# HGRN2 beside attention heads: half-masked copies, one step a round, and the gaps of the running sums on GpSimd

**Trace summary.** The page is one execution under the profiler, slowest core; times in us unless marked ns, Lnnn a source line. Parts: engine busy times, 40 slices in busy tenths (PEclk is TensorE's granted clock), DMA queues, the critical chain, the costliest instruction groups (busy, mean ns, idle before and its releaser), DMA issues.

```text
span 3608.3 us, 37132 instructions
## 1 busy us (share of the span) xinstructions
PE 3397.4 (94%) x15674; PEld 2720.6 (75%) x15674; DVE 1260.0 (35%) x2034; ACT 1128.3 (31%) x1552; POOL 1211.9 (34%) x292
## 2 busy tenths in 40 slices
PE   7997899999987999999998999999999989769999
PEld 5675688886755888888887788887888867658887
DVE  6337430315365422222124441224121253663122
ACT  3244431323243432322223332223222233433222
POOL 2220244443210344444443334443444332024442
PEclk9998899999987999999999999999999999879999
DMA  4110133332200232333323223333433323023332
GB/s 126 59 59 1 47 94 94 98 95 71 70 24 12 71 105 94 94 94 93 105 83 110 70 72 92 105 105 111 133 89 99 92 78 119 1 59 97 101 90 75
DMA packets 462492, 296.76 MB, mean 82 GB/s; under 512 B 14328, under 2 KB 454318, under 8 KB 462270
## 3 DMA queue, kind: packets, MB, share of 16 engines
q1 hardware_dynamic: 453808, 277.09, 26.4%
q10 hardware_dynamic: 8518, 17.30, 1.4%
HBM read 285.97 MB, written 8.39 MB: 82 GB/s over the span
## 4 chain that ended last, share of the span: by engine, by line
PE 86%; DVE 10%; ACT 3%; issue 1%; POOL 0%; DMA 0%; SPq 0%; DVEq 0%; ACTq 0%
PE bank L675 25%; PE bank L676 24%; PE bank L677 24%; PE bank L417 8%; PE bank L717 1%; PE bank L719 1%; PE bank L718 1%; DVE ta L1537 1%; DVE scr L2196 1%; DVE x L1135 1%; DVE ta L1133 1%; DVE qkv L2475 0%; DVE ta L2472 0%; ACT u L1988 0%; DVE tb L2473 0%
## 5 line engine op out<-in xcount | busy, mean ns | idle before, releaser
L606 POOL TENSOR_TENSOR wlo<-raw,whi 128x2048 fp32r<-128x2048 f32 (+3 forms) x277 | 1174.0, 4238 | 2305.6 <-ACT whi L581 2305.6
L675 PE MATMUL bank<-xh,whi 128*128 128x512 f32 x2304 | 917.3, 398 | 20.2 <-DVE xl L1159 15.3
L676 PE MATMUL bank<-xl,whi 128*128 128x512 f32 x2304 | 901.3, 391 | 0.0
L677 PE MATMUL bank<-xh,wlo 128*128 128x512 f32 x2304 | 900.9, 391 | 0.0
L581 ACT ACTIVATE whi<-raw 128x2048 fp32r<-128x2048 f32 (+3 forms) x279 | 491.4, 1761 | 565.7 <-PE bank L677 537.1
L675 PEld LDWEIGHTS bank<-xh,whi 128*128 128x128 f32 x2304 | 435.1, 189 | 137.0 <-issue 30.3
L677 PEld LDWEIGHTS bank<-xh,wlo 128*128 128x128 f32 x2304 | 434.9, 189 | 92.7
L676 PEld LDWEIGHTS bank<-xl,whi 128*128 128x128 f32 x2304 | 435.4, 189 | 87.5 <-issue 1.4
L675 PE MATMUL bank<-ah,whi 128*128 128x512 f32 x1216 | 474.1, 390 | 5.2 <-POOL wlo L606 5.2
L676 PE MATMUL bank<-al,whi 128*128 128x512 f32 x1216 | 473.7, 390 | 0.0
L677 PE MATMUL bank<-ah,wlo 128*128 128x512 f32 x1216 | 473.5, 389 | 0.0
(11 more groups left out here) (384 smaller groups left out, 3209.9 us busy)
## 6 DMA issues: line engine op xcount, KB each, us to landing
raw<-in_ffn_w_gate SPq DMA_DIRECT2D x85, 512.0 KB, 4.0
raw<-in_ffn_w_up SPq DMA_DIRECT2D x85, 512.0 KB, 5.3
raw<-in_w_up SPq DMA_DIRECT2D x64, 512.0 KB, 4.7
raw<-in_w_down SPq DMA_DIRECT2D x64, 512.0 KB, 5.0
raw<-in_w_in SPq DMA_DIRECT2D x56, 512.0 KB, 4.7
raw<-in_ffn_w_down SPq DMA_DIRECT2D x64, 384.0 KB, 4.1
raw<-in_ffn_w_down SPq DMA_DIRECT2D x64, 320.0 KB, 3.8
raw<-in_w_out SPq DMA_DIRECT2D x16, 512.0 KB, 4.2
```

The lines of the kernel that those rows point to most:

```text
L606: g.e.tensor_tensor(self.wlo[slot][:, 0:n], self.raw[slot][:, 0:n], self.whi[slot][:, 0:n].bitcast(F32), ALU.subtract).then_inc(self.lo_ma ...
L675: pe.e.matmul(bank, hi[:, at:at + P], xh, start=k == ks[0], stop=False)
L676: pe.e.matmul(bank, hi[:, at:at + P], xl, start=False, stop=False)
L677: last = pe.e.matmul(bank, lo[:, at:at + P], xh, start=False, stop=k == ks[-1])
```

**Old kernel.**

| what | before |
|---|---|
| time, median of 3 runs | 3610.74 us |
| the profiled execution's own time | 3609.81 us |
| its span | 3608.3 us |
| TensorE matmul busy | 3397.4 us (94%) |
| VectorE busy | 1260.0 us (35%) |
| ScalarE busy | 1128.3 us (31%) |
| GpSimd busy | 1211.9 us (34%) |
| chain that ended last: PE, DVE, ACT | 86%, 10%, 3% |

**Computes.**

```python
def hgrn2_chunkwise(q, logf, k, v):
    ...
    causal = jnp.tril(jnp.ones((L, L), dtype=bool))[..., None]
    def step(S, xs_c):
        qb, gb, kb, vb = xs_c
        Bc = jnp.cumsum(gb, axis=-2)
        diff = Bc[..., :, None, :] - Bc[..., None, :, :]
        decay = jnp.exp(jnp.where(causal, diff, NEG_BIG))
        A = jnp.einsum('bhtk,bhsk,bhtsk->bhts', qb, kb, decay)
        o = jnp.einsum('bhts,bhsv->bhtv', A, vb) + jnp.einsum('bhtk,bhkv->bhtv', qb * jnp.exp(Bc), S)
        BL = Bc[..., -1:, :]
        S_new = jnp.exp(BL[..., 0, :])[..., None] * S + jnp.einsum('bhsk,bhsv->bhkv', kb * jnp.exp(BL - Bc), vb)
        return S_new, o
...
def first_block(...):
    ...
        y_m = mlstm_mixer(...)
        y_a = diff_attention(...)
        y_h = hgrn2_mixer(hq, hf, hi, hg, lower_bounds[l], hgrn_norm_g[l])
        mix = jnp.concatenate([y_m, y_a, y_h], axis=-1).astype(x.dtype)
        x = x + jnp.einsum('bte,ed->btd', mix, w_out[l])
```

**Change tried.** The gaps of the running sums are made by GpSimd in a function of its own, placed in its program behind the low part of the first unit of the output projection. The masked copy takes only the columns of the odd half-blocks (the mask is cut in the same way, and is zero in the others). The helper that gave HGRN2 four steps in three rounds beside the heads is dropped: it has one step a round.

```diff
-def often(steps):
-
-    for i, _ in enumerate(steps):
-        if i % 4 != 1:
-            yield
...
+        self.h_g = self.new_signal("hgrn_gap")
...
-            r = cut(b[i])[:, :, 0, half - 1:half].to_broadcast([P, T // (2 * half), half])
-            v.wait_ge(done, done["z", l, i, n - 1] if n else done["b", l, i])
-            v.e.tensor_tensor(cut(dd[i])[:, :, 1, :], cut(b[i])[:, :, 1, :], r, ALU.subtract)
-            v.e.tensor_tensor(cut(dd[i])[:, :, 0, :], r, cut(b[i])[:, :, 0, :], ALU.subtract).then_inc(done.tick("gap", l, i, n), 1)
             yield
             yield
             v.wait_ge(a, a["decay", l, i, n])
...
                 for e in range(2):
-                    mask = self.level[:, n:n + 1, :].to_broadcast([P, NB, P])
+                    half = LEVELS[n]
+                    mask = self.level[:, n, :].rearrange("p (m h b) -> p m h b", h=2, b=half)[:, :, 1, :].unsqueeze(1).to_broadcast([P, NB, HD // half, half])
+                    asking = lambda t: t.rearrange("p (c m h b) -> p c m h b", c=NB, h=2, b=half)[:, :, :, 1, :]
                     v.wait_ge(pe, pe["level", l, i, n, e])
                     v.wait_ge(done, done["level", l, i, n - 1, e] if n else done["same", l, i, e])
-                    v.e.copy_predicated(blocks(at[i][e]), mask, blocks(both[e][:])).then_inc(done.tick("level", l, i, n, e), 1)
+                    v.e.copy_predicated(asking(at[i][e]), mask, asking(both[e][:])).then_inc(done.tick("level", l, i, n, e), 1)
                 yield
...
+    def pool_hgrn(self, l):
+        g, done, v = self.g, self.h_g, self.h_v
+        b, dd = self.hgrn_parts()[0:2]
+        for i in range(2):
+            for n, half in enumerate(LEVELS):
+                cut = lambda t: t.rearrange("p (m h b) -> p m h b", h=2, b=half)
+                r = cut(b[i])[:, :, 0, half - 1:half].to_broadcast([P, T // (2 * half), half])
+                g.wait_ge(v, v["z", l, i, n - 1] if n else v["b", l, i])
+                g.e.tensor_tensor(cut(dd[i])[:, :, 1, :], cut(b[i])[:, :, 1, :], r, ALU.subtract)
+                g.e.tensor_tensor(cut(dd[i])[:, :, 0, :], r, cut(b[i])[:, :, 0, :], ALU.subtract).then_inc(done.tick("gap", l, i, n), 1)
...
-            a.wait_ge(v, v["gap", l, i, n])
+            a.wait_ge(self.h_g, self.h_g["gap", l, i, n])
             a.e.activation(dd[i], dd[i], ACT.Exp).then_inc(done.tick("decay", l, i, n), 1)
...
-            yield from weave((other_heads(), 1), (often(line), 1))
+            yield from weave((other_heads(), 1), (line, 1))
...
+                if ph.name.startswith("in_ah") and j == 9:
+                    self.pool_hgrn(int(ph.name[5]))
```

**Outcome.** Change in run time: -1.0%.

The changed kernel takes 3573.36 us (median of 4 runs, 3572.01 to 3576.21) against 3611.15 us for the kernel before in the same comparison: a ratio of 0.9896, 95% interval 0.9879 to 0.9913, or 37.8 us less.

A forecast was written before the change was run, and what follows sets the result against it. It took VectorE to bound the shared stretch's first half and the heads' short-step chains the second. Of about 17 us of VectorE time freed per layer, 10 were counted, 20 in all, giving 3591 us, range 3575 to 3606.

The forecast's parts named there:

- VectorE is the fullest engine in the first half, and TensorE is held: First half of the stretch where mixer and attention heads share engines: VectorE busy 27.89 of 37 us, TensorE held.
- The slower pace moves some levels into the second half, and that hides more of them: Mixer levels move to the stretch's second half, where VectorE is busy only 16.98 of 30 us; no size given.
- A little over half of the 17 us a layer, 20 in all: Gain expected from about 17 us of VectorE time freed per layer: 10 us a layer, 20 in all.
- The copies halve, 0.6 us less a level: A mixer level's two masked copies on VectorE (1.24 us) write half the columns, saving an estimated 0.6 us.
- 1.15 us for a gap on GpSimd, a loop of 2.7 us: A level's pair of differences takes 1.15 us on GpSimd against 0.64 on VectorE; the level's loop about 2.7 us.
- The mixer's tail ends behind the heads: Strongest way to slower: state, norm and output product end behind the heads, giving 3625 us; chance of slower 0.07.

**Why the prediction was right in its side and wrong in its size.**

The main cause is the pace. Dropping the helper that gave HGRN2 four steps in three rounds beside the attention heads, with nothing else changed, took 22.3 us off (3609.46 to 3587.13 us). The heads come in two pairs, one behind the other; beside the first pair of the first layer, TensorE's waits for the masked copies of HGRN2 fell from 15.0 to 4.4 us by that alone. The two changes that take work off VectorE, at the old pace, took 6.1 us off (3603.36 us). All three together take 37.8 us off in their own comparison, 36.1 us against the 3609.46 us of this one: once the steps are spread, the lighter VectorE work is worth some 14 us.

- **"VectorE is the fullest engine in the first half, and TensorE is held": right as a reading, wrong as a bound.** With 11.9 us of VectorE's work taken out of the first pair of heads and the pace as before, that stretch of the first layer shortened by 3.9 us. The rounds there also carried the mixer's TensorE and ScalarE steps, in order on each engine; 425 matmuls stayed, and TensorE's 56 us busy with them, and it still waited 11.6 us for the copies. The fullest engine was one link of a loop through several engines.
- **"The slower pace moves some levels into the second half, and that hides more of them": right in kind, and the step that failed in size.** It was booked as help for VectorE's saving and given no price of its own. At one step a round the first pair of heads holds 8 levels of the mixer in place of 12, and the whole step chain of four levels leaves it, not only the VectorE part: the stretch went from 76.5 to 63.9 us by the pace alone in the first layer, while the second pair took the levels in the same 72 us, with 14 matmuls of the output projection put off behind it.
- **"A little over half of the 17 us a layer, 20 in all": mis-sized.** 37.8 us were measured. The runs give the pace as the first term of the sum, 22 us, and the VectorE work as the second, some 14 us on top.
- **"The copies halve, 0.6 us less a level": wrong for 4 of 14 levels.** Pairs of copies in runs of 1 or 2 columns took 1.3 us, as full ones did; in runs of 4 and more 0.75 us, about half a microsecond less. What was left of the saving still counted: with the new pace and the gaps on GpSimd, full copies cost some 14 us (3587.49 us).
- **"1.15 us for a gap on GpSimd, a loop of 2.7 us": nearly right.** A difference took 0.61 us where nothing held it (up to 1.06 us else), a pair then 1.18 us, and the fastest levels followed each other in 2.72 us. Starting earlier shortens ScalarE's waits for the gap in the first layer, from 19.5 us with the gaps back on VectorE to 11.4 us. But these gaps are worth 6.8 us in the changed kernel (3580.15 us with them back on VectorE), and nothing as long as the copies are full (3587.49 us, against 3587.13 us for the pace alone).
- **"The mixer's tail ends behind the heads": did not come about, but is near.** The mixer's tail still ends shortly ahead of the heads: in the first layer the output projection, which needs it, starts 5.2 us ahead of the heads' last TensorE step (382.91 and 388.12 us), against 30.2 us in the kernel before. Spreading the mixer's first steps still more, to three in four rounds, and hurrying the rest made the second pair of heads 15.7 us longer in the first layer, and the total 3588.57 us.

How far an even pace matters in each half: with one step a round up to the end of the first pair and the old pace from there, the kernel took 3583.11 us. Of the 30.0 us between the old pace (3603.36 us, with the lighter VectorE work) and the new one, some 20 us come with the first pair and some 10 us with the second. Why a crowded second pair is slow remains open in part: TensorE waits there for no longer than in the changed kernel, but it is busy for longer, with more matmuls and, where the first steps were spread still more, at a lower mean clock (0.66 against 0.80).

**What to carry to other kernels.**

Where several chains are woven by rounds on in-order engines, the ratio of their steps is a parameter of its own; try it before making single steps cheaper. Of the four paces tried here with the lighter VectorE work, the fastest was the one whose mixer ended the least ahead of the heads; that this is a rule isn't shown. Cut such a stretch at the milestones of each chain and compare the lengths and the waits, not the busy shares: work that moves into a part which doesn't get longer costs nothing there, up to a limit that has to be measured, but count also what moves out of that part in return. Two cheaper steps of one loop may each be worth little alone and more together, so take them out one at a time from the full change, too.

**What the hardware showed that was not expected.**

A VectorE operation on 128x4 numbers, 0.16 us otherwise, took 4.30 us in both layers of the changed kernel, for as long as a low part of GpSimd ran. The timeline of the kernel after, layer 0:

```profile
383.49 4.54 POOL L600 TENSOR_TENSOR wlo<-raw,whi 128x2048 fp32r<-128x2048 f32 x1 [42.26 <-ACT whi L575]
383.54 0.18 DVE L1949 RECIPROCAL tiny<-tiny 128x4 f32<-128x4 f32 x1 [0.24 <-ACT tiny L2000]
383.75 4.30 DVE L1951 TENSOR_TENSOR tiny<-tiny 128x4 f32<-128x4 f32 x1
387.98 0.17 DVE L1949 RECIPROCAL tiny<-tiny 128x4 f32<-128x4 f32 x1
388.11 0.97 PEld L411 LDWEIGHTS bank<-const,tiny 128*128 128x128 f32 x8 [0.65 <-DVE tiny L1951]
388.12 1.16 PE L411 MATMUL bank<-const,tiny 128*128 128x128 f32 x8 [0.22 <-DVE tiny L1951]
```

The reciprocal, with one input, passes beside the running GpSimd operation; the product with two waits until GpSimd ends at 388.0 us, and TensorE's weight load waits behind it. With the pace alone the same product took up to 4.31 us, and in the kernel before never over 0.17 us. The chain that ended last holds 4.32 us of it, but that isn't what it cost: in its program TensorE has 12 matmuls of the output projection ahead of that weight load, it works on them from 382.9 to 387.9 us, and it then stands idle for 0.22 us (0.26 us in layer 1). The Trainium skill, on the page "SBUF — State Buffer", section "Who interferes with whom", says that a VectorE instruction with two SBUF inputs contends with a GpSimd instruction that reads SBUF, that their shared ports are an exclusive lock, and that the order of issue decides who blocks; the trace agrees, with 4.30 us for 0.16 us of work behind a GpSimd operation that began 0.26 us earlier. What the kernel would gain without this meeting wasn't tried.
